# Causal attention with forget gates: the gate sums as two rows beside a head's keys

**Profiler page.** One profiled execution on the slowest core, in us unless ns is written; L12 is line 12 of the kernel. 1 busy time (PEld: TensorE's weight loads), 2 busy tenths in 40 slices (PEclk: granted clock), 3 DMA queues, 4 the chain that ended last, 5 costly groups with the idle time before them and its releaser, 6 DMA issues.

```text
span 2043.4 us, 23856 instructions
## 1 busy us (share of the span) xinstructions
PE 1952.2 (96%) x8936; PEld 1523.8 (75%) x8936; DVE 1211.7 (59%) x1778; ACT 901.9 (44%) x1487; POOL 93.2 (5%) x172
## 2 busy tenths in 40 slices
PE   4999999999989989999999899999999999999896
PEld 1778876655687868888888688887888887776585
DVE  5686656656585687677655536556544554445645
ACT  4443235555563542333333325434524664445642
POOL 1001100000000000111000000000010000000000
PEclk8999999999999999999999999999999999999998
DMA  8335510010204422355211733344431010003053
GB/s 340 109 109 189 182 62 11 1 52 0 94 1 144 166 96 104 132 204 190 69 72 54 277 133 119 119 136 147 150 121 65 32 42 32 21 21 134 1 175 123
DMA packets 63200, 216.07 MB, mean 106 GB/s; under 512 B 6896, under 2 KB 8048, under 8 KB 62832
## 3 DMA queue, kind: packets, MB, share of 16 engines
q1 hardware_dynamic: 43472, 141.15, 20.2%
q0 software_dynamic: 19616, 73.41, 10.0%
HBM read 177.30 MB, written 34.60 MB: 104 GB/s over the span
## 4 chain that ended last, share of the span: by engine, by line
PE 86%; DVE 6%; ACT 3%; DMA 2%; issue 2%; SPq 1%; POOL 0%; DVEq 0%; ACTq 0%
PE ps L1143 15%; PE ps L1145 14%; PE ps L1144 14%; PE ps L1278 9%; PE ps L1434 6%; PE ps L1436 6%; PE ps L1435 6%; PE ps L1255 3%; PE ps L1256 3%; PE ps L1220 2%; DMA w_raw<-in_weights 1%; DMA cmask<-in_consts 1%; SPq L2702 1%; PE ps L1223 1%; DVE w_lo L2026 1%
## 5 line engine op out<-in xcount | busy, mean ns | idle before, releaser
L1143 PE MATMUL ps<-h_hi,w_hi 128*128 128x512 f32 x832 | 335.1, 403 | 17.5 <-DVE h_lo L2063 10.8
L1145 PE MATMUL ps<-h_hi,w_lo 128*128 128x512 f32 x832 | 326.1, 392 | 0.0
L1144 PE MATMUL ps<-h_lo,w_hi 128*128 128x512 f32 x832 | 325.4, 391 | 0.0
L2026 DVE TENSOR_TENSOR w_lo<-w_raw,w_hi 128x1024 fp32r<-128x1024 f32 x139 | 170.0, 1224 | 250.1 <-ACT w_hi L1568 248.6
L1568 ACT ACTIVATE w_hi<-w_raw 128x1024 fp32r<-128x1024 f32 x140 | 147.7, 1056 | 259.9 <-DMA w_raw<-in_weights 258.2
L2153 DVE TENSOR_REDUCE mh<-ps 128x1 f32<-128x512 f32 (+1 forms) x224 | 140.3, 630 | 158.7 <-PE ps L1220 67.6
L1143 PEld LDWEIGHTS ps<-h_hi,w_hi 128*128 128x128 f32 x832 | 157.6, 189 | 55.6 <-issue 12.0
L1145 PEld LDWEIGHTS ps<-h_hi,w_lo 128*128 128x128 f32 x832 | 156.9, 189 | 33.9
L1144 PEld LDWEIGHTS ps<-h_lo,w_hi 128*128 128x128 f32 x832 | 157.2, 189 | 31.6 <-issue 1.4
L1143 PE MATMUL ps<-hid_hi,w_hi 128*128 128x512 f32 x352 | 139.4, 396 | 7.2 <-DVE hid_late_lo L2026 2.8
L1434 PE MATMUL ps<-t_hi,pair_S_r 128*128 128x512 f32 x352 | 137.3, 390 | 3.5 <-DVE pair_S_r L2026 2.6
(11 more groups left out here) (385 smaller groups left out, 3821.9 us busy)
## 6 DMA issues: line engine op xcount, KB each, us to landing
w_raw<-in_weights SPq DMA_DIRECT2D x140, 512.0 KB, 3.5
ada_next<-in_ada POOLq DMA_DIRECT2D x32, 512.0 KB, 4.7
ada_last<-in_ada POOLq DMA_DIRECT2D x24, 512.0 KB, 5.5
pair_gate<-in_weights SPq DMA_DIRECT2D x22, 512.0 KB, 3.6
pair_up<-in_weights SPq DMA_DIRECT2D x22, 512.0 KB, 4.5
ada_first<-in_ada SPq DMA_DIRECT2D x8, 1024.0 KB, 14.9
m_scratch<-y POOLq DMA_DIRECT2D x12, 512.0 KB, 4.9
hid_scratch<-hid_out POOLq DMA_DIRECT2D x22, 256.0 KB, 2.3
```

Of the source, the lines that this page charges most:

```text
L1143: e.matmul(o, w_hi[slot][:, tile_of(kw)], hi, start=start, stop=False, skip_group_check=skip)
L1144: e.matmul(o, w_hi[slot][:, tile_of(kw)], lo, start=False, stop=False, skip_group_check=skip)
L1145: return e.matmul(o, w_lo[slot][:, tile_of(kw)], hi, start=False, stop=stop, skip_group_check=skip)
L2026: return e.tensor_tensor(dst, src, hi.bitcast(F32), ALU.subtract)
```

**Timings so far.**

| what | value |
|---|---|
| median of 3 runs | 2046.29 us (2044.4 to 2046.68) |
| profiled execution, its own time | 2045.2 us |
| span of its trace | 2043.4 us |
| PE busy | 1952.2 us, 96% of the span |
| DVE, ACT, POOL busy | 1211.7, 901.9, 93.2 us |
| TensorE clock granted, mean | 0.99 |
| chain that ended last, PE's share | 86% |

**Task.**

```python
def forgetting_attention(q, k, v, f_logit):
    cum = jnp.cumsum(jax.nn.log_sigmoid(f_logit.astype(jnp.float32)), axis=1)
    ...
    def one_block(args):
        qb, cb, n = args
        s = jnp.einsum('bhqd,bhkd->bhqk', qb, kh, preferred_element_type=jnp.float32) * scale
        s = s + cb[..., None] - cum[:, :, None, :]
        causal = key_pos[None, :] <= q_pos[:, None]
        s = jnp.where(causal, s, -jnp.inf)
        p = jax.nn.softmax(s, axis=-1)
        return jnp.einsum('bhqk,bhkd->bhqd', p.astype(vh.dtype), vh)
```

**Patch.** The sums of a head now stand in `ka`, in rows 64 (hi) and 65 (low), beside the unrounded copy of the keys. `qa` of a fox job is now the rounded q (hi) with ones in rows 64 and 65, and `qq` is [q low; q]. A fox maximum is one product of 66 rows, `qa` by `ka`. The scores' second product has 97 rows: the row of maxima moved to row 96 (a row of ones in `ka`), rows between are zero. The exponential has no bias. The row pair of each head comes by a DMA from `cum_split` on POOL's queue.

Gone are L1223, `sel_f` with its DMA and copy, the eight transposes and the copy to `cum_cols`, and three waits. New are one ACT copy of 64x512 for each fox job, eight DMAs of 2x1024 on POOL and eight memsets in `set3` (17 instead of 9). SP no longer waits for the positions' DMA behind `angle`. The wait for `xb_kept`, until now ahead of the `sel_f` copy on ACT, stands ahead of the first forget-gate copy.

```diff
@@ attention plan
-        put(*before, 0, 0, ("khi", "fox", h, 0))
+        put(*before, 0, 0, ("gaterows", h), ("khi", "fox", h, 0))
@@ max_unit on PE
-                    if kind != "full":
-                        e.wait_ge(s["cum_lo"], 1)
-                        e.wait_ge(s["fsel_made"], 1)
+                    if kind == "fox":
+                        e.wait_ge(s["gate_rows"], 16 * (h + 1))
...
-                    x = e.matmul(ps[:, bank, 0:k1 - k0], q(qt), A.kk[kb][:, k0:k1], start=True, stop=(kind == "full"), skip_group_check=True)
-                    if kind == "fox":
+                    if kind == "full":
+                        x = e.matmul(ps[:, bank, 0:k1 - k0], q(qt), A.kk[kb][:, k0:k1], start=True, stop=True, skip_group_check=True)
+                    else:
                         diagonal = k1 == (qt + 1) * P
-                        x = e.matmul(ps[:, bank, 0:k1 - k0], sel_f[:, h, :], cum_split[:, k0:k1], start=False, stop=not diagonal,
-                                     skip_group_check=True)
+                        x = e.matmul(ps[:, bank, 0:k1 - k0], A.qa[b][0:66, tile_of(qt - 4 * n)], A.ka[kb][0:66, k0:k1], start=True,
+                                     stop=not diagonal, skip_group_check=True)
@@ scores on PE
-                    x = e.matmul(o, A.ka[kb][0:65, keys], A.qa[b][0:65, q], start=False, stop=not masked, skip_group_check=True)
+                    rows = slice(0, A.max_row + 1)
+                    x = e.matmul(o, A.ka[kb][rows, keys], A.qa[b][rows, q], start=False, stop=not masked, skip_group_check=True)
@@ cums on PE
-                for kt in range(KT):
-                    x = e.transpose(ps[:, 7, kt * 8:(kt + 1) * 8], cum2[:, tile_of(kt)], ident[0:8, 0:8])
@@ q_high and scores on ACT
+                if kind == "fox":
+                    copy(AB[kind].qa[job % 3][0:64, :], q_src(kind, h, n))
                 copy(AB[kind].qq[job % 3][rows_of(h), :], q_src(kind, h, n)).then_inc(s["q_hi"], 1)
...
-                e.activation(A.pf[p3][:, c0:c1], ps[:, bank, c0:c1], ACT.Exp, scale=SC, **bias).then_inc(s["p_exp"], 1)
+                e.activation(A.pf[p3][:, c0:c1], ps[:, bank, c0:c1], ACT.Exp, scale=SC).then_inc(s["p_exp"], 1)
@@ q_low on DVE
-                low_part(A.qa[b][0:64, :], q_src(kind, h, n), A.qq[b][rows_of(h), :]).then_inc(s["q_lo"], 1)
+                to = A.qq[b][rows_of(h), :] if kind == "fox" else A.qa[b][0:64, :]
+                low_part(to, q_src(kind, h, n), A.qq[b][rows_of(h), :]).then_inc(s["q_lo"], 1)
@@ set_rows and gate_rows on POOL
+                rows = [x for i in range(2) for x in ((A.ka[i][64:97, :].bitcast(F32), 0.0), (A.ka[i][96:97, :].bitcast(F32), 1.0), (A.v[i][:, :, 64:P], 1.0))]
+                rows += [x for i in range(3) for x in ((A.qa[i][64:97, :].bitcast(F32), 0.0), (A.qa[i][64:66, :].bitcast(F32), 1.0))]
...
+            def gate_rows(h):
+                e.wait_ge(s["sc"], k_free("fox", h))
+                if h == 0:
+                    e.wait_ge(s["cum_lo"], 1)
+                    e.wait_ge(s["at_set"], constants_set("fox", 0))
+                else:
+                    e.wait_ge(s["gate_rows"], 16 * h)
+                e.dma_start(A2.ka[h % 2][64:66, :], cum_split[h:h + 33:32, :]).then_inc(s["gate_rows"], 16)
```

More of the change, by code:

```diff
@@ L779, in build @@
         area = Area(160, 168)
-        sel_f = area("sel_f", [P, 8, P], F32R)
         cum_split = area("cum_split", [P, T], F32R)
@@ L790, in build @@
         AB = {"full": A1, "fox": A2, "band": A2}
+        A1.max_row, A2.max_row = 64, 96
         low = Area(0, 36)
@@ L942, in constants_set @@
         def constants_set(kind, i):
-            return 13 if kind != "full" else 2 * (i + 1)
+            return 21 if kind != "full" else 2 * (i + 1)
         def q_src(kind, h, n):
@@ L1685, in mrow @@
                 q_free(job)
-                e.activation(A.qa[b][64:65, :], ps[0:1, aux_bank("mrow", kind, h, n), :], ACT.Copy, scale=-1.0).then_inc(s["row"], 1)
+                row = slice(A.max_row, A.max_row + 1)
+                e.activation(A.qa[b][row, :], ps[0:1, aux_bank("mrow", kind, h, n), :], ACT.Copy, scale=-1.0).then_inc(s["row"], 1)
                 if kind == "band":
                     e.wait_ge(s["row"], m)
-                    e.wait_ge(s["fsel_made"], 1)
                     if m > 18:
                         e.wait_ge(s["sink_mm"], m - 18)
-                    e.activation(sink_f[b2][64:65, :], A.qa[b][64:65, :].bitcast(F32), ACT.Exp, bias=col("sinks", h)[64:65, :],
+                    e.activation(sink_f[b2][64:65, :], A.qa[b][row, :].bitcast(F32), ACT.Exp, bias=col("sinks", h)[row, :],
                                  scale=SC).then_inc(s["sink_f"], 1)
                     e.wait_ge(s["sink_f"], m - 16)
-                    e.wait_ge(s["at_set"], 10)
+                    e.wait_ge(s["at_set"], 18)
                     copy(sink_h[b2][64:65, :], sink_f[b2][64:65, :]).then_inc(s["sink_h"], 1)
@@ L1706, in scores @@
                     e.wait_ge(s["m_kept"], kept(QM + 3, QM + 7, OM + 3))
-                bias = {"bias": cum_cols[:, units_of(kind, h, n)[u][0][0], h:h + 1]} if kind == "fox" else {}
-                e.activation(A.pf[p3][:, c0:c1], ps[:, bank, c0:c1], ACT.Exp, scale=SC, **bias).then_inc(s["p_exp"], 1)
+                e.activation(A.pf[p3][:, c0:c1], ps[:, bank, c0:c1], ACT.Exp, scale=SC).then_inc(s["p_exp"], 1)
             def take(kind, h, n):
@@ L1929, in half @@
                 copy(y2[SQ + j][:, half_of(n)], ps[:, j % 2, :]).then_inc(s["y2_out"], 1)
-            def set2():
-                e.wait_ge(s["sel_in"], 48)
-                e.wait_ge(s["xb_kept"], 32)
-                e.wait_ge(s["h_lo"], low_no("nt", "pre", 1, KT - 1))
-                copy(sel_f[:, :, :].rearrange("p k c -> p (k c)"), sel_raw2[:, :]).then_inc(s["fsel_made"], 1)
             def y2_out(t, n):
@@ L1943, in y2_out @@
                 if t == FG:
+                    if n == 0:
+                        e.wait_ge(s["xb_kept"], 32)
                     e.activation(f_pre2[:, half_of(n)], src[0:8, :], ACT.Identity, bias=col("b_fgate")[0:8, :])
@@ L1978, in cums @@
                 copy(cum_split[0:8, :], f_log2[:, :]).then_inc(s["cum_hi"], 1)
-                e.wait_ge(s["fg_tr"], 1)
-                copy(cum_cols[:, :, :].rearrange("p a b -> p (a b)"), ps[:, 7, 0:64]).then_inc(s["cols_made"], 1)
             def sines():
@@ L2686, in gpsimd @@
             work = {"yt": y_tile, "start": start, "condl": condition, "adal": ada_load, "rtab": rope_tables, "keep": keep, "keep_x1": keep_x1, "hk": keep_hid, "hl": load_hid,
-                    "ft": final_normed, "y2": keep_z, "spill": spill, "set3": set3}
+                    "ft": final_normed, "y2": keep_z, "gaterows": gate_rows, "spill": spill, "set3": set3}
             for kind, *which in plan.steps:
@@ L2767, in angle @@
                 e.dma_start(pos_i[:, :], a["positions"].to_broadcast([P, T])).then_inc(s["sel_in"], 16)
-                e.wait_ge(s["h_lo"], low_no("nt", "pre", 1, KT - 1))
-                e.wait_ge(s["sel_in"], 32)
-                e.dma_start(sel_raw2[:, :], a["sel_f"].rearrange("p k c -> p (k c)")).then_inc(s["sel_in"], 16)
             def swap(i):
@@ L2907, in lay_out @@
         sel[[at_row, 64 + at_row], k, :] = 1.0
-    sel_f = np.zeros((P, 8, P), f)
-    for k in range(8):
-        sel_f[[k, 32 + k], k, :] = 1.0
     return {"weights": weights, "ada": ada, "cond": cond, "x": x, "small": small, "consts": consts, "rope": rope,
-            "sel": sel, "sel_f": sel_f, "positions": np.ascontiguousarray(i["positions_2"])}
+            "sel": sel, "positions": np.ascontiguousarray(i["positions_2"])}
 def kernel(**inputs):
```

31 lines of the change are left out of this document (12 added, 19 removed).

**Outcome.** The kernel now needs 0.64% less time.

The changed kernel takes 2031.68 us (median of 4 runs, 2029.21 to 2034.42), the kernel before beside it 2046.49 us. The ratio is 0.9936, 95% interval 0.9920 to 0.9951: 13.1 us less, between 10 and 16. A second series of five runs gave 0.9946 (0.9932 to 0.9960). The profiled execution takes 2029.2 us, its span is 2027.4.

A forecast was written before the change was run, and what follows sets the result against it. PE sets the pace, but stands idle ahead of some row turns. Products 17.8 and transposes 0.7 give 18.5 us gross; less 4.2 of losses, 14.3 net: 2046.3 to 2032.0 us, range 2027 to 2037.

The forecast's parts named there:

- (5,1) and (6,1): Late fox row turns: PE 0.64 us earlier, release 0.34 later, stall grows 0.98 us at each, 2.0 us lost.
- (7,1): Last fox row turn, DVE busy with output projection gates: of 0.87 us of products 0.23 won, 0.64 lost.

The follow-up runs named there:

- kernel without sums: The kernel before without its 96 L1223 products and with the column of sums set to zero, no extra ACT copy; 2035.4 us, ratio 0.9948.
- gates behind (7,1): Changed kernel with the last band tile's low part moved to the start of (7,1), first fox tiles' gates from (7,1) unit 1 on; 2029.58 us, ratio 0.9925.
- kernel with late rows: Changed kernel with the row pairs of heads 2 to 7 fetched four score units later; 2048.3 us, ratio 1.0021 to the kernel before.

**What to carry over.**

Work taken from the engine that sets the pace is won start to start, by its columns, everywhere but ahead of the points where that engine waits; there each microsecond taken only lengthens a wait. These points are found before the change is built, by asking of each wait what released it and what stands in that engine's queue ahead of the releaser. An added operation of 0.5 us is judged by what stands behind it in its own queue, and not by how busy its engine is; and when the queues have been shortened at one point, look at the order of the operations there (a division that nobody waits for, gates that are due some us later), since this order cost more than all that the change added.

**What was not expected of the hardware.**

**A wait of 1.7 to 1.9 us may or may not halve the clock.** At (5,1) and (6,1) the profiles of the changed kernel, its variants and the kernel without sums show 18 waits of 1.65 to 1.88 us. At 11 of them the granted clock fell to 0.50 (1.2 GHz), between 0.7 us ahead of the wait's end and 2.1 us behind it; at 7 it stayed at 1.00 (2.4 GHz), the two kinds at the same turn with the same wait. Busy time behind (6,1) in the changed kernel and in the one with gates behind (7,1), both after 1.87 us:

```profile
1884.00:1890.00 6.00, 5.21 (x31) 3.31 (x31) 4.19 (x10) 4.18 (x9) 0.00 (x0) 1.00 0.00 0
```

```profile
1884.00:1890.00 6.00, 5.97 (x20) 4.08 (x20) 3.33 (x7) 3.69 (x7) 0.00 (x0) 0.50 0.00 0
```

Where it fell it cost 1.3 to 1.6 us behind (5,1) and 1.6 to 2.8 behind (6,1), once 4.7 (the stretches of the table against those without a fall). Behind the waits of up to 1.44 us at the fox row turns it never fell, and behind those of 1.69 us and more at (7,1) in 10 profiles of 11 (not in the kernel with late rows, after 2.69). That kernel has three waits of 1.77 to 2.03 us for row pairs besides, with one fall. The change lengthened waits of 0.81 and 1.12 us into this range. Two of its four runs took 2029.2 to 2029.3 us at a mean clock of 0.991, two 2034.1 to 2034.4 at 0.988; two falls of the clock would make up most of that. It is not shown that they do, since a run without a profile doesn't tell where its clock fell. It fits that the ratios give 11 to 13 us where the profile without a fall gives 13.7. Against it stands that the kernel before scatters as widely (2040.1 to 2050.0 us in 14 runs, mean clock 0.993 to 0.988), with waits of only 0.81 and 1.12 us at these two turns in its profile.

**A difference can come from where nothing was changed.** Of the 16.0 us between the spans 2.25 arose ahead of 1401 us. Timelines of PE, before and changed, at the same product:

```profile
1166.13 0.79 PE L1143 MATMUL ps<-hid_hi,w_hi 128*128 128x512 f32 x1 [2.14 <-DVE w_lo L2026]
...
1167.14 0.63 PE L1145 MATMUL ps<-hid_hi,w_lo 128*128 128x512 f32 x1
1167.57 0.63 PE L1143 MATMUL ps<-hid_hi,w_hi 128*128 128x512 f32 x1
```

```profile
1165.42 0.50 PE L1140 MATMUL ps<-hid_hi,w_hi 128*128 128x512 f32 x1 [0.59 <-DVE w_lo L2013]
...
1165.98 0.39 PE L1142 MATMUL ps<-hid_hi,w_lo 128*128 128x512 f32 x1
1166.21 0.40 PE L1140 MATMUL ps<-hid_hi,w_hi 128*128 128x512 f32 x1
```

The one waits 2.14 us and goes on at 0.43 us a product, the other waits 0.59 and goes on at 0.23, with the same instructions in both. The clock granted behind the waits, as busy time by stretch, before and changed, is 0.50 in the one and 1.00 in the other:

```profile
1166.10:1169.30 3.20, 3.17 (x8) 2.50 (x9) 2.36 (x6) 1.29 (x3) 0.00 (x0) 0.50 1.03 390
```

```profile
1165.40:1168.60 3.20, 3.18 (x14) 2.64 (x15) 2.36 (x6) 1.30 (x3) 0.00 (x0) 1.00 1.03 389
```

With such a scatter ahead of the change, stretches are to be compared, not spans.
